# Semaphores of four stages kept apart and cleared once, behind the odd heads

### What does this kernel compute?

```python
def even_layer(x, ...):
    h = rms_norm(x, norm_g)
    aq, ak, av, az, ab, aa, bq, bk, bv, bg = split_cols(h @ w_in, EVEN_SPLITS)
    ...
    o_a, s_delta_new = gated_delta_chunked(aq, ak, av, g, beta, s_delta)      # heads_A
    o_b, s_ret_new = retention_chunked(...)                                   # heads_B
    y = jnp.concatenate([o_a, o_b], -1) @ w_out                               # output_projection
    return x + y, ...

def odd_layer(x, ...):
    h = rms_norm(x, norm_g)
    cq, ck, cv, cg, cf, dq, dk, dv, dg = split_cols(h @ w_in, ODD_SPLITS)
    o_c = fox_attend(...)                                                     # odd_heads, prompt
    o_d = merge_branches(...)                                                 # odd_heads, prompt
    y = jnp.concatenate([o_c, o_d], -1) @ w_out                               # finish, with the sample's attention
    return x + y, ...
```

### What was edited?

The semaphores of `heads_A`, `heads_B`, `output_projection` and `odd_heads` come from a stack of contexts, `k.held`, that lives across these stages, so each stage has numbers of its own. The three first stages only note theirs in a list. `odd_heads` clears the list and its own semaphores in one clearing block, 126 in all, and closes the stack. What `k.held` was is now `k.kept`. The stages' own blocks, and the barriers at their ends, are as they were.

```diff
-        held = lambda n: k.held.enter_context(nc.semaphore(n))
+        held = lambda n: k.kept.enter_context(nc.semaphore(n))
 ...
 def heads_A(nc, k, io):
-        sem = lambda n: c.enter_context(nc.semaphore(n))
+        sem = lambda n: k.held.enter_context(nc.semaphore(f"heads_A_{n}"))
 ...
-    clear(nc, list(s.values()))
+    k.used += list(s.values())
 ...
 def heads_B(nc, k, io):
-        sem = lambda n: c.enter_context(nc.semaphore(n))
+        sem = lambda n: k.held.enter_context(nc.semaphore(f"heads_B_{n}"))
 ...
-    clear(nc, list(s.values()))
+    k.used += list(s.values())
 ...
 def output_projection(nc, k, io, layer):
-        sem = lambda n: c.enter_context(nc.semaphore(f"{n}_{layer}"))
+        sem = lambda n: k.held.enter_context(nc.semaphore(f"output_projection_{n}"))
 ...
-    clear(nc, [*wo_loaded, *o_loaded, y_made, ...])
+    k.used += [*wo_loaded, *o_loaded, y_made, ...]
 ...
 def odd_heads(nc, k, io):
-        sem = lambda n: c.enter_context(nc.semaphore(n))
+        sem = lambda n: k.held.enter_context(nc.semaphore(f"odd_heads_{n}"))
 ...
-    clear(nc, list(s.values()))
+    clear(nc, k.used + list(s.values()))
+    k.held.close()
 ...
 def build(nc, io, const_names, stop=99):
-        k.held = c
+        k.kept, k.held, k.used = c, ExitStack(), []
```

More of the change, by code:

```diff
@@ L1422, in _ @@
                 act.activation(k.rstd, total.rearrange("p n c -> p (n c)"), ACT.Exp, scale=-0.5).then_inc(logged, 1)
-    clear(nc, [*wo_loaded, *o_loaded, y_made, y_added, w_loaded, w_scaled, sq_made, sq_added, sq_summed, logged])
+    k.used += [*wo_loaded, *o_loaded, y_made, y_added, w_loaded, w_scaled, sq_made, sq_added, sq_summed, logged]
 def odd_heads(nc, k, io):
```

### What does the profiler show before the change?

The page is one execution under the profiler, slowest core; times in us unless marked ns, Lnnn a source line. Parts: engine busy times, 40 slices in busy tenths (PEclk is TensorE's granted clock), DMA queues, the critical chain, the costliest instruction groups (busy, mean ns, idle before and its releaser), DMA issues. The chain is left out here.

```text
span 4408.8 us, 58259 instructions
## 1 busy us (share of the span) xinstructions
PE 4045.7 (92%) x23591; PEld 2511.7 (57%) x23591; DVE 1685.8 (38%) x3827; ACT 935.2 (21%) x1549; POOL 153.3 (3%) x80
## 2 busy tenths in 40 slices
PE   7989999998898999899999999999999998899897
PEld 4575856657455555454565666666565655344443
DVE  2564736556132122212334242424141425444442
ACT  3332323233010110112222222222222222000111
POOL 1000000000000000000000000000000000000000
PEclk8999989999899999899999999999999998999898
DMA  4010020101533541400101010101020103889887
GB/s 119 6 31 14 6 44 6 45 6 21 173 114 98 174 127 67 118 32 11 39 20 39 20 39 20 39 22 46 15 61 0 61 20 111 273 290 310 292 294 232
DMA packets 248393, 380.29 MB, mean 86 GB/s; under 512 B 20426, under 2 KB 151375, under 8 KB 245435
## 3 DMA queue, kind: packets, MB, share of 16 engines
q1 hardware_dynamic: 189598, 187.89, 14.8%
q10 hardware_dynamic: 48528, 152.06, 10.1%
q0 software_dynamic: 10000, 36.61, 2.4%
HBM read 328.93 MB, written 114.56 MB: 101 GB/s over the span
## 5 line engine op out<-in xcount | busy, mean ns | idle before, releaser
L468 PE MATMUL ps<-xT,big 128*128 128x416 f32 x2560 | 911.9, 518 | 16.7 <-PEq L152 13.4
L1570 PE MATMUL ps<-xT,big 128*128 128x416 f32 x2560 | 902.2, 512 | 0.0
L468 PEld LDWEIGHTS ps<-xT,big 128*128 128x128 f32 x2560 | 491.9, 193 | 433.9 <-issue 429.3
L1570 PEld LDWEIGHTS ps<-xT,big 128*128 128x128 f32 x2560 | 484.2, 190 | 398.5 <-issue 397.9
L1726 DVE TENSOR_TENSOR big<-ps,rstd 128x416 f32<-128x416 f32 x160 | 94.6, 591 | 800.1 <-PE ps L1570 800.1
L2139 PE MATMUL ps<-o_words,big 128*128 128x512 f32 x512 | 287.1, 649 | 22.6 <-DVE xT L2293 14.0
L1647 PE MATMUL ps<-vtok,wt 128*128 128x128 f32 x1696 | 237.1, 279 | 23.6 <-DVE wt L1800 23.0
L1368 PE MATMUL ps<-big,wout 128*128 128x416 f32 x640 | 226.6, 516 | 18.8 <-DMA big<-scr_o 18.8
L2236 DVE STREAM_TRANSPOSE big<-rstd 128x512 f32<-128x512 f32 x312 | 207.9, 692 | 70.8 <-DMA rstd<-in_cache_fox_k 55.4
L483 DVE TENSOR_TENSOR big<-ps,rstd 128x416 f32<-128x416 f32 x100 | 59.1, 591 | 448.0 <-PE ps L468 447.8
L1647 PEld LDWEIGHTS ps<-vtok,wt 128*128 128x128 f32 x1696 | 208.9, 191 | 37.0 <-DVE wt L1800 36.1
(11 more groups left out here) (441 smaller groups left out, 4887.6 us busy)
## 6 DMA issues: line engine op xcount, KB each, us to landing
rstd<-in_cache_fox_k SPq DMA_DIRECT2D x256, 256.0 KB, 4.3
vring<-in_cache_fox_v ACTq DMA_DIRECT2D x240, 256.0 KB, 4.8
out_win_k_sample<-in_cache_win_k ACTq DMA_DIRECT2D x8, 4088.0 KB, 28.4
out_win_v_sample<-in_cache_win_v ACTq DMA_DIRECT2D x8, 4088.0 KB, 41.0
big<-in_w_in_even SPq DMA_DIRECT2D x32, 512.0 KB, 10.7
big<-in_w_in_odd SPq DMA_DIRECT2D x32, 512.0 KB, 6.8
o_words<-scr_o POOLq DMA_DIRECT2D x8, 2048.0 KB, 11.2
rstd<-in_cache_win_k SPq DMA_DIRECT2D x56, 256.0 KB, 5.7
```

Of the source, the lines that this page charges most:

```text
L468: last = pe.matmul(k.ps[banks[at % 2]][:, 0:CH], k.w[:, j, m * P:(m + 1) * P], k.xT[:, j, n * CH:(n + 1) * CH], start=(j == 0), stop=(j == ...
L1570: last = pe.matmul(k.ps[PBANK[at % 2]][:, 0:CH], k.w[:, j, m * P:(m + 1) * P], k.xT[:, j, n * CH:(n + 1) * CH], start=(j == 0), stop=(j == ...
```

### How long did it take before?

| | us |
|---|---|
| median of 3 runs | 4418.51 (4411.53 to 4419.02) |
| the profiled execution: its own time | 4410.71 |
| the profiled execution: its span | 4408.8 |
| PE busy | 4045.7 (92%) |
| DVE busy | 1685.8 (38%) |
| ACT busy | 935.2 (21%) |
| `heads_A` ends, `heads_B` begins | about 1121 |
| `heads_B` ends, `output_projection` begins | about 1779 |
| `output_projection` ends, `odd_heads` begins | about 2025 |
| `odd_heads` ends, `finish` begins | about 3703 |

### What was predicted before the run?

It took the clearing blocks at the boundaries, where every engine waits, to be all on the path: 3 us given back less 2 us of growth, about 1 us off 4418.51 us, 4417.5 us; predicted 4417 us, range 4409 to 4423 us.

### Did it help?

The kernel needs nearly the same time, 0.17% less.

| | before | after |
|---|---|---|
| median of 17 runs each | 4415.03 us (4403.25 to 4424.16) | 4405.55 us (4398.32 to 4415.15) |
| ratio of the runs | | 0.9983, 95% interval 0.9975 to 0.9991 |
| profiled execution: span | 4408.8 us | 4407.4 us |
| `heads_B`, first product to the barrier at its end | 1121.49 to 1778.1: 656.6 us | 1117.98 to 1767.4: 649.4 us |

The change makes the kernel 0.17% faster, 7.5 us by the ratio (4 to 11 us by its interval) and 9.5 us by the medians. I forecast 4417 us, in 4409 to 4423 us. The two profiled executions differ by 1.4 us only, since the one of after was about 7 us longer in `finish` (3694.4 to 4407.0 us, against 3702.7 to 4408.3 us). A single span can't carry the comparison; the stages can.

What follows compares the result with a forecast made beforehand.

Steps and rivals of the forecast that it cites:

- the three blocks: Clearing blocks at the first three stage boundaries: removing them gives back about 1.3 + 0.95 + 0.7 = 3 us.
- the growth of the last block: The one clearing block left, after the last of the four stages: 17 more TensorE clears at 0.115 us, 2 us.
- the sum itself: Whole kernel: 3 us given back less 2 us of growth, about 1 us saved, 0.02% of 4418.51 us: 4417.5 us.
- its rival on the last stage: Last stage starts at another offset; ten single-transfer waits each 1 us longer give 4427 us; slower by over 0.2%: chance 0.07.
- the three times of before: Whole kernel: three earlier times spread over 7.5 us, so about 1 us saved can't be told from nothing.

### Why was the prediction wrong?

The prediction took the change for a matter of the boundaries' own length, and on that it was near. It put the three blocks at 1.3, 0.95 and 0.7 us, 3 us in all, and the growth of the last block at 2 us. In the trace of before the three take 1.3, 1.0 and 0.7 us. In the trace of after the first boundary takes 0.1 us where it took 1.4, and the last block takes 3.3 us where it took 1.3: about 1 us on balance.

The step that failed is the sum itself: "about 1 us saved ... 4417.5 us" lets every stage behind a boundary cost what it cost before. What such a stage might gain or lose by another start it put at nothing, without a reason, but for its rival on the last stage. The stage behind the first boundary, `heads_B` with the retention heads, became 7.2 us shorter with the same instructions, 649.4 us for 656.6. The measured gain is 7.5 us (4 to 11).

**The main cause.** In the second retention head VectorE's product at line 1223 and GpSimd's scaling of the next weights at line 459 start within about a microsecond of each other, and the later one is held up until the earlier is done; call it the meeting. When GpSimd is first, the product takes 7.2 to 7.8 us instead of 1.2, TensorE waits 7.0 to 7.6 us for what follows it where it otherwise waits 1.0, and the stage takes 656.6 to 658.6 us (three traces); when VectorE is first, or GpSimd is made to wait, it takes 648.5 to 649.5 us (five traces). That this is the gain was tested from both sides: with GpSimd held back until VectorE is through, the kernel before took 4404.35 us where it took 4413.6 beside it, and the changed kernel 4405.17 us where it took 4405.55 in its own comparison. Without the meeting the change is worth nothing measurable.

**Why the change moves the meeting.** It is the first boundary: with its block alone gone, the kernel took 4404.39 us beside 4417.94 for the kernel before. It isn't the time saved there: with that block three times, 2.6 us more, the kernel took 4412.31 us, still 0.12% (0.03 to 0.21) faster than before. Nor the semaphores' numbers: with these kept apart and the blocks in place it took 4413.38 us beside 4413.6. What goes with it in every trace is the clock. With one block at the boundary (three kernels) TensorE's granted clock (1.00 is 2.4 GHz) in 22 us after the second head's projections was 0.92, with a short fall from 2.4 to 1.2 GHz; with none, three or eight (five kernels) it was 1.00. Counted from the request for the next weights, VectorE comes to its product after 28.1 us with the fall and after 26.5 without it, and GpSimd, when the weights have landed, after 26.2 to 27.9, so that VectorE was too late both times with the fall and only once in four without it. That the clock is what moves VectorE is read from these traces; no run changed the clock alone.

**What stays open.** Why the start of the stage decides where the clock falls was not tried; it is seen in eight traces, of one execution each, and nothing more. How often either engine is first in executions without a trace is inferred from the times alone. The trace of the kernel with the first block three times shows that the clock is not the whole of it: there it stayed at 1.00, VectorE came as early as in the changed kernel, and GpSimd was still first, by 0.33 us, as its weights had landed early. What made that kernel's median 5 us faster is therefore not seen in its trace. With the first block alone gone the gain was 14.6 us (9 to 20), and why it was more than the 7.5 us of the whole change was not tried. The changed kernel's times still reach 4415.15 us, so the meeting may still occur in some of its executions.

The rival in the prediction was of the right kind and looked at the wrong stage, and the wrong way: it had the last stage's transfers meet otherwise and the kernel slower, 4427 us. It gave that stage's transfers 4 to 10 us each; in the trace of before those on the path take 4.1 to 17.2 us. The last stage was 7 us longer in the trace of after (712.6 us for 705.6), but that was one execution; it does not show in the times.

The prediction remarked that the three times of before spread over 7.5 us and called the change invisible for that; with 17 runs of each kernel it could be seen. The spread itself is no sign of the meeting: with GpSimd held back the times of the kernel before still spread over 14 us (4394.65 to 4408.69). The hint stood in the trace of before: one operation of 7.2 us beside three of 1.2 us, same line and same shape.

### What carries over to other kernels?

Before costing a change of a microsecond or two, look for operations of one line and one shape whose longest is several times their median: each may be a meeting that a shift can undo or bring about, and it can be worth more than the change. Where one of the two engines has time to spare, as GpSimd has here (busy 21 us of the stage's 656.6), let it wait for the other by a semaphore; that gave 9 us in one line of code, and takes the matter out of chance. A gain that comes from who happens to be first is not the change's own and may be lost with the next one.

### What did the runs show of the hardware?

- A product of VectorE with both inputs in SBUF (32x1024 f32, 1.21 us alone) took 7.23, 7.76 and 7.82 us when it came 0.86, 0.33 and 0.27 us after GpSimd's product on SBUF (7.01 us). GpSimd's took 7.79, 8.08 and 7.16 us when it began while VectorE's was running.
- Eight clearing blocks in a row at the first boundary took 10.7 us (1118.3 to 1128.97), 1.3 us each. With three boundaries so, some 21 us more of blocks, the kernel took 16 us longer (10 to 22).
- TensorE's clears in one block follow each other at about 0.12 us, 25 of them from 3691.3 to 3694.1 us, and the barrier comes 0.3 us later.
